# First stage of a hybrid attention and expert block: loads, norm, turns and the first two projection blocks in another order

## The chip, the cores and the metric

One Trainium2 chip; the program runs on one of its cores. The metric is the device time of one execution in microseconds, the median of several runs. The kernel before takes 971.28 us (median of 3 runs, 970.77 to 971.62).

## The reference

The input is a stream of 1024 frames of width 1024 behind 16 learned meta tokens (48 empty slots ahead of them are masked out). What the change touches is the first lines of the layer:

```python
u = _rms_norm(h, attn_norm_g)             # x * rsqrt(mean(x*x) + eps) * g, for 16 meta tokens + 1024 frames
z = u @ w_in + b_in                       # 512 q, 128 k, 128 v, 512 pool, 2 x 1024 gate columns
ya = _swa_sink_attention(q, k, v, sinks, rel_bias) @ w_attn_out   # chunks of 64, 2 chunks + meta as keys, bias by distance
yp = _pool_mixer(p, valid, pool_w, pool_scale) @ w_pool_out       # running means over 2, 4, 8, 16 frames
h = h + (sigmoid(gz[0]) * ya + sigmoid(gz[1]) * yp) @ w_o
h = h + _hier_moe(_rms_norm(h, ffn_norm_g), ...)                  # 16 experts, 2 per token
return _rms_norm(h, final_norm_g)
```

All is float32.

## The kernel before

Every engine has a program written out by hand in program order, and semaphores join them. The products are made in three passes: a value is split into `hi` (rounded, on ScalarE) and `lo` (the remainder, on VectorE), and `product` (L442 to L448) adds hi x hi, hi x lo and lo x hi in one PSUM bank. A weight block `raw` of 128x1024 is split into `w_hi` (`round_block`, L715) and `w_lo` (`keep_lo`, L991), in two slots.

**First stage.** SyncE's queue loads in this order: the constants, the eight 128-row tiles of x (`x_in`; the parameters after the fourth), the meta tokens, weight blocks 0 and 1, and small tables (L319 to L337). Then it waits for `rel_sb` (L341), stores the 8x272 table of distance biases 64 times to DRAM (`rel_scratch`, L342), waits for that (L343), and reads it back with twelve skewed loads into `bias` (L348, L351). Only then does `load_blocks` (L354) bring weight block 2 and the rest.

ScalarE squares and sums each tile (L724, L730) and the meta tokens (L733), and takes roots (L726, L735). VectorE makes means and inverse roots in two groups of four tiles, `inverse_root` (L982), and scales each tile into `u_tok` (L1002, L1023). TensorE, after 40 transposes of the identity (L418), turns `u_tok` by 128x128 tiles, four to a step and eight steps to a half of the frames (L429); ScalarE makes `u_hi` of each step (L744) and VectorE `u_lo` (L1010). Then come the meta tokens and the matmul for the bias table (L435, L440). All 17 pieces of `u_hi` and `u_lo` and `rel_sb` must be there (L451 to L453) before the first product.

**Projection.** `project(n, s)` (L455) makes block n of ten: 8 slices k, each 3 column groups c (352, 344 and 344 columns, PSUM banks 3s to 3s+2) and 3 products, so 72 matmuls. ScalarE and VectorE read the banks into `z` (L759, L1045), and then split weight block n+2 into the slot that is free. GpSimd clears `q_bd` (L1371), mixes the four pool blocks once blocks 0 to 3 are read (`pool_a`, `pool_b`, L1379 to L1384), and after block 9 stages keys and queries (L1393 to L1406). Attention, which uses `bias` first at L1054 and L1063, the gates, the output product and the experts follow in this order.

Of the kernel before, what the change touches and what calls it, by code (L numbers as in the profile page):

```python
# [30 lines left out]
ACT = mybir.ActivationFunctionType  # L31
# [75 lines left out]
def build(nc, A, out):  # L107
    ctx = ExitStack()
    with ctx:
# [28 lines left out]
        junk = at("junk", [P, D], F32, T0)  # L138

# [95 lines left out]
        def bk(i):  # L235
# [17 lines left out]
        u_scaled, u_turned, u_hi_ready, u_lo_ready = sem("u_scaled"), sem("u_turned"), sem("u_hi_ready"), sem("u_lo_ready")  # L253
        proj_done, proj_read0, proj_read1 = sem("proj_done"), sem("proj_read0"), sem("proj_read1")
# [5 lines left out]
        q_ready, v_ready, k_ready, k_meta_ready, q_zeroed = (  # L260
            sem("q_ready"), sem("v_ready"), sem("k_ready"), sem("k_meta_ready"), sem("q_zeroed"))
# [56 lines left out]
        def _(sp):  # L318
            sp.dma_start(cst[:], A["consts"]).then_inc(consts_in, 16)  # L319
            for i in range(4):  # L320
                sp.dma_start(x_in[:, i, :], A["x"][i]).then_inc(x_loaded[i], 16)
            sp.dma_start(par[:], A["params"]).then_inc(params_in, 16)
            for i in range(4, TT):
                sp.dma_start(x_in[:, i, :], A["x"][i]).then_inc(x_loaded[i], 16)
            sp.dma_start(meta_in[:], A["meta"]).then_inc(meta_loaded, 16)

# [12 lines left out]
            sp.wait_ge(rel_copied, 1)  # L341
            sp.dma_start(rel_d.ap().rearrange("q h n -> h q n"), bc(rel_sb[:], 1, CHUNK)).then_inc(rel_stored, 16)  # L342
            sp.wait_ge(rel_stored, 16)  # L343
            for ver in range(3):
                for g in range(NKV):
                    rows = slice(64 * g, 64 * g + 64)
                    band0 = g * NQT * RELS + REL0 - CHUNK
                    sp.dma_start(bias[rows, ver, :, 0:2 * CHUNK],  # L348
                                 bass.AP(rel_d, band0, [[NHEADS * RELS - 1, CHUNK], [RELS, NQT], [1, 2 * CHUNK]])).then_inc(bias_in, 16)
                    meta0 = g * NQT * RELS + REL0 + PAD - CHUNK * (ver + 1)  # L350
                    sp.dma_start(bias[rows, ver, :, 2 * CHUNK:KEYS],  # L351
                                 bass.AP(rel_d, meta0, [[NHEADS * RELS - 1, CHUNK], [RELS, NQT], [1, META]])).then_inc(bias_in, 16)
# [56 lines left out]
        def _(pe):  # L409
# [3 lines left out]
            pe.wait_ge(consts_in, 16)  # L413
# [7 lines left out]
            n = 0  # L421
            for hf in range(2):
                for i in range(4):
                    pe.wait_ge(u_scaled, 4 * hf + i + 1)
                for k in range(KT):
                    after(pe, u_hi_ready, n - 3)
                    after(pe, u_lo_ready, n - 3)
                    for i in range(4):
                        last = nc.tensor.transpose(bk(4 + n % 4)[:, i * P:(i + 1) * P],  # L429
                                                   u_tok[:, 4 * hf + i, k * P:(k + 1) * P], ident)  # L430
                    last.then_inc(u_turned, 1)
                    n += 1
            pe.wait_ge(meta_scaled, 1)
            for k in range(KT):
                last = nc.tensor.transpose(bk(2)[:, k * META:(k + 1) * META], meta_u[:, k * P:(k + 1) * P],  # L435
                                           cst[0:META, C_ID:C_ID + META])
            last.then_inc(u_turned, 1)

            pe.wait_ge(relw_in, 32)
            mm(bk(3)[0:NHEADS, 0:RELS], rel_w[:], rel_oh[:], start=True, stop=True).then_inc(rel_mm, 1)  # L440
# [10 lines left out]
            pe.wait_ge(u_hi_ready, 17)  # L451
            pe.wait_ge(u_lo_ready, 17)
            pe.wait_ge(rel_copied, 1)  # L453

            def project(n, s):  # L455
                pe.wait_ge(blk_hi, n + 1)
                pe.wait_ge(blk_lo, n + 1)
                after(pe, proj_read0, n - 1)
                after(pe, proj_read1, n - 1)
                for k in range(KT):  # L460
                    w = (u_hi[:, k, :], u_lo[:, k, :])
                    for c in range(3):
                        last = product(bk(3 * s + c)[:, 0:WIDE[c + 1] - WIDE[c]], s, k, w, slice(WIDE[c], WIDE[c + 1]),
                                       k == 0, k == KT - 1)
                last.then_inc(proj_done, 1)

            pairs(pe, NPROJ, project)
# [156 lines left out]

            pe.wait_ge(any_ready, 1)
# [86 lines left out]
        def _(act):  # L712
# [8 lines left out]
            for i in range(4):  # L721
                act.wait_ge(x_loaded[i], 16)
                after(act, sumsq, i)
                fn(junk[:], x_in[:, i, :], ACT.Square, accum_out=st[:, 0, i:i + 1]).then_inc(sumsq, 1)  # L724
            act.wait_ge(ms_ready, 1)
            fn(st[:, 2, 0:4], st[:, 1, 0:4], ACT.Sqrt).then_inc(rt_ready, 1)  # L726
            for i in range(4, TT):
                act.wait_ge(x_loaded[i], 16)
                act.wait_ge(sumsq, i)
                fn(junk[:], x_in[:, i, :], ACT.Square, accum_out=st[:, 0, i:i + 1]).then_inc(sumsq, 1)  # L730
            act.wait_ge(meta_loaded, 16)
            act.wait_ge(sumsq, TT)
            fn(junk[0:META, :], meta_in[:], ACT.Square, accum_out=st[0:META, 0, TT:TT + 1]).then_inc(sumsq, 1)  # L733
            act.wait_ge(ms_ready, 2)
            fn(st[:, 2, 4:TT], st[:, 1, 4:TT], ACT.Sqrt)  # L735
            fn(st[0:META, 2, TT:TT + 1], st[0:META, 1, TT:TT + 1], ACT.Sqrt).then_inc(rt_ready, 1)

            act.wait_ge(consts_in, 16)
            act.wait_ge(params_in, 16)
            n = 0  # L740
            for hf in range(2):
                for k in range(KT):
                    act.wait_ge(u_turned, n + 1)
                    fn(u_hi[:, k, META + hf * HALF:META + (hf + 1) * HALF], bk(4 + n % 4), ACT.Copy, scale=par[:, G_A + k:G_A + k + 1]).then_inc(u_hi_ready, 1)  # L744
                    n += 1
                round_block(hf, 1)
            act.wait_ge(meta_ready, 1)
            fn(u_hi[:, :, 0:META], meta_g[:], ACT.Copy).then_inc(u_hi_ready, 1)
            act.wait_ge(rel_mm, 1)
            fn(rel_sb[:], bk(3)[0:NHEADS, 0:RELS], ACT.Copy).then_inc(rel_copied, 1)  # L750
# [115 lines left out]
            def sumsq_h(i):  # L866
                act.wait_ge(h_ready, i + 1)
                act.wait_ge(sumsq, TT + 1 + i)
                fn(junk2[:], h[:, i, :], ACT.Square, accum_out=st[:, 0, i:i + 1]).then_inc(sumsq, 1)
                act.wait_ge(ms_ready, 3 + i)  # L870
                fn(st[:, 2, i:i + 1], st[:, 1, i:i + 1], ACT.Sqrt).then_inc(rt_ready, 1)
# [84 lines left out]
            for n, (a, b) in enumerate(LAST_GROUPS):  # L956
# [4 lines left out]
                act.wait_ge(ms_ready, 3 + TT + n)  # L961
# [6 lines left out]
        def _(dve):  # L968
# [28 lines left out]
            dve.wait_ge(sumsq, 4)  # L997
            mean_sq((0, 4)).then_inc(ms_ready, 1)
            dve.wait_ge(rt_ready, 1)
            inverse_root((0, 4))  # L1000
            for i in range(4):
                v.tensor_scalar(u_tok[:, i, :], x_in[:, i, :], st[:, 3, i:i + 1], None, ALU.mult).then_inc(u_scaled, 1)  # L1002
            dve.wait_ge(consts_in, 16)
            dve.wait_ge(params_in, 16)
            n = 0

            def u_lo_step(hf, k, n):
                dve.wait_ge(u_hi_ready, n + 1)
                cols = slice(META + hf * HALF, META + (hf + 1) * HALF)
                v.scalar_tensor_tensor(out=u_lo[:, k, cols], in0=bk(4 + n % 4), scalar=par[:, G_A + k:G_A + k + 1],  # L1010
                                       in1=u_hi[:, k, cols].bitcast(F32), op0=ALU.mult, op1=ALU.subtract).then_inc(u_lo_ready, 1)

            dve.wait_ge(sumsq, TT + 1)
            mean_sq((4, TT))
            mean_sq((TT, TT + 1), META).then_inc(ms_ready, 1)
            dve.wait_ge(rt_ready, 2)
            inverse_root((4, TT))
            inverse_root((TT, TT + 1), META)
            v.tensor_scalar(meta_u[:], meta_in[:], st[0:META, 3, TT:TT + 1], None, ALU.mult).then_inc(meta_scaled, 1)
            for k in range(KT // 2):  # L1020
                u_lo_step(0, k, k)
            for i in range(4, TT):
                v.tensor_scalar(u_tok[:, i, :], x_in[:, i, :], st[:, 3, i:i + 1], None, ALU.mult).then_inc(u_scaled, 1)  # L1023
            for k in range(KT // 2, KT):
                u_lo_step(0, k, k)
            keep_lo(0, 0)
            for k in range(KT):
                u_lo_step(1, k, KT + k)
# [511 lines left out]
```

## Time and profile before

| | |
|---|---|
| median of 3 runs | 971.28 us |
| the profiled execution | 972.29 us, its span 970.2 us |
| mean granted TensorE clock | 0.935 |
| TensorE busy | 841.6 us, 87% of the span |
| VectorE, ScalarE, GpSimd busy | 447.7, 387.4, 194.3 us |
| DMA traffic | 143.79 MB, mean 148 GB/s |

Times in the rows are microseconds from the start of the span unless marked ns. PE is TensorE's matmul, PEld its weight load, DVE VectorE, ACT ScalarE, POOL GpSimd, SPq SyncE's DMA queue. "L12" is line 12 of the kernel; where the same line stands for many pieces, the tile's name tells them apart. A granted clock of 1.00 is the full 2.4 GHz, 0.50 is 1.2 GHz.

### The profile page before, as it was taken

Reading aid. Unit: us, or ns where it says so; the run is one execution under the profiler, and the core shown is the slowest. Engines: PE = TensorE matmul, PEld = TensorE weight load, DVE = VectorE, ACT = ScalarE, POOL = GpSimd, SP = SyncE. Lnnn points to the kernel's source line nnn. Section 1 sums busy time; section 2 is a strip of 40 time slices with the busy share of each in tenths; the row PEclk is TensorE's granted clock in tenths of the full one; section 3 lists DMA queues with packets and bytes.
Section 4 is the critical chain, followed back from the end, with each engine's and each line's share of the span. In section 5 each row is a group of like instructions: output and inputs, shape, how many; then the busy total and the mean of one; then the engine's idle time right before and its main releaser. Section 6 shows DMA issues by size and latency. Waiting matters only on the chain.

```text
span 970.2 us, 14322 instructions
## 1 busy us (share of the span) xinstructions
PE 841.6 (87%) x4247; PEld 703.5 (73%) x4248; DVE 447.7 (46%) x721; ACT 387.4 (40%) x623; POOL 194.3 (20%) x245
## 2 busy tenths in 40 slices
PE   4789999999999999999979998759989899999600
PEld 4689998687777777588868887747777688778400
DVE  3611222443243333255563222654677756666368
ACT  6411113564555554221132111124577556556322
POOL 0002922011011100000000000021443334344180
PEclk8899999999999999999999999688999999999955
DMA  6141111122112111643302121065789977876284
GB/s 251 21 127 44 44 43 44 43 87 87 52 77 86 65 65 66 270 167 130 141 33 98 76 87 44 1 229 183 282 303 366 340 267 264 290 290 240 107 346 173
DMA packets 42885, 143.79 MB, mean 148 GB/s; under 512 B 5944, under 2 KB 8152, under 8 KB 42856
## 3 DMA queue, kind: packets, MB, share of 16 engines
q1 hardware_dynamic: 30168, 96.74, 28.0%
q0 software_dynamic: 7056, 25.69, 7.1%
q10 hardware_dynamic: 5632, 20.97, 5.7%
q8 instruction: 17, 0.28, 0.1%
q14 instruction: 12, 0.10, 0.0%
HBM read 113.48 MB, written 29.92 MB: 148 GB/s over the span
## 4 chain that ended last, share of the span: by engine, by line
PE 72%; DVE 11%; DMA 7%; ACT 4%; issue 4%; SPq 1%; ACTq 1%; POOL 0%; POOLq 0%; DVEq 0%
PE bank L446 12%; PE bank L447 12%; PE bank L448 12%; PE bank L652 6%; PE bank L654 5%; PE bank L653 5%; PE bank L598 3%; PE bank L600 3%; PE bank L599 3%; DMA ew_raw<-w_gu 3%; PE bank L496 2%; PE bank L646 2%; PE bank L613 2%; DMA rel_scratch<-rel_sb 1%; DVE h L1339 1%
## 5 line engine op out<-in xcount | busy, mean ns | idle before, releaser
L446 PE MATMUL bank<-u_hi,w_hi 128*128 128x512 f32 (+2 forms) x496 | 182.9, 369 | 6.9 <-DVE w_lo L994 2.9
L447 PE MATMUL bank<-u_lo,w_hi 128*128 128x512 f32 (+2 forms) x496 | 180.5, 364 | 0.0
L448 PE MATMUL bank<-u_hi,w_lo 128*128 128x512 f32 (+2 forms) x496 | 179.3, 362 | 0.0
L1286 DVE TENSOR_TENSOR ew_lo<-ew_raw,ew_hi 128x1024 f32 (+1 forms) x96 | 112.3, 1221 | 35.2 <-ACT ew_hi L903 35.1
L903 ACT ACTIVATE ew_hi<-ew_raw 128x1024 f32 (+1 forms) x96 | 94.6, 1054 | 39.2 <-DVE idx L1275 26.1
L446 PEld LDWEIGHTS bank<-u_hi,w_hi 128*128 128x128 f32 x496 | 94.8, 191 | 19.0 <-ACT z L759 3.1
L994 DVE TENSOR_TENSOR w_lo<-raw,w_hi 128x1024 fp32r<-128x1024 f32 x34 | 47.8, 1405 | 127.2 <-ACT w_hi L718 127.1
L448 PEld LDWEIGHTS bank<-u_hi,w_lo 128*128 128x128 f32 x496 | 94.8, 191 | 11.1
L447 PEld LDWEIGHTS bank<-u_lo,w_hi 128*128 128x128 f32 x496 | 94.9, 191 | 10.0
L652 PE MATMUL bank<-ew_hi,x_hi 128*128 x192 | 82.1, 427 | 12.6 <-DVE x_lo L1290 11.2
L653 PE MATMUL bank<-ew_lo,x_hi 128*128 x192 | 78.8, 410 | 0.0
L654 PE MATMUL bank<-ew_hi,x_lo 128*128 x192 | 78.4, 409 | 0.0
L1423 POOL COPY idx_s<-idx 128x1 int32 (+1 forms) x25 | 12.4, 496 | 307.6 <-DVE idx L1275 304.2
L718 ACT ACTIVATE w_hi<-raw 128x1024 fp32r<-128x1024 f32 x34 | 36.0, 1058 | 57.2 <-PE bank L448 26.9
L652 PEld LDWEIGHTS bank<-ew_hi,x_hi 128*128 128x128 f32 x192 | 38.4, 200 | 24.0 <-issue 16.1
L598 PE MATMUL bank<-wo_hi,mix_hi 128*128 128x512 f32 x128 | 51.1, 399 | 4.9 <-DVE wo_lo L1150 4.9
L1401 POOL COPY q_bd<-z 64x256 f32 (+1 forms) x32 | 23.5, 735 | 146.7 <-PE bank L496 145.6
L599 PE MATMUL bank<-wo_lo,mix_hi 128*128 128x512 f32 x128 | 50.7, 396 | 0.0
L600 PE MATMUL bank<-wo_hi,mix_lo 128*128 128x512 f32 x128 | 50.7, 396 | 0.0
L1418 POOL TENSOR_TENSOR spare<-spare 128x1 f32<-128x1 f32 x49 | 18.5, 378 | 148.9 <-ACT y_sb L923 132.4
L759 ACT ACTIVATE z<-bank,par 128x352 f32 (+3 forms) x20 | 9.9, 547 | 92.8 <-PE bank L448 92.8
L799 ACT ACTIVATE sig<-bank,par 128x512 f32<-128x512 f32 x32 | 22.0, 687 | 61.6 <-PE bank L448 61.4
(230 smaller groups left out, 1555.6 us busy)
## 6 DMA issues: line engine op xcount, KB each, us to landing
ew_raw<-w_gu SPq DMA_DIRECT2D x64, 512.0 KB, 5.7
raw<-w_seq SPq DMA_DIRECT2D x34, 512.0 KB, 3.3
ew_raw<-w_d SPq DMA_DIRECT2D x32, 512.0 KB, 7.4
sig_scratch<-sig ACTq DMA_DIRECT2D x16, 512.0 KB, 2.7
sig<-sig_scratch ACTq DMA_DIRECT2D x8, 1024.0 KB, 5.0
y_g<-y_scratch SPq DMA_DIRECT2D x8, 1024.0 KB, 12.0
x_in<-x SPq DMA_DIRECT2D x8, 512.0 KB, 8.2
wo_raw<-w_o SPq DMA_DIRECT2D x1, 4096.0 KB, 15.0
```

Source lines behind the costliest of these rows:

```text
L446: mm(dst, wh, hi[:, cols], start=first, stop=False)
L447: mm(dst, wh, lo[:, cols], start=False, stop=False)
L448: return mm(dst, wl, hi[:, cols], start=False, stop=last_)
L598: mm(dst, mix_hi[:, k, tok], wo_hi[:, k, cols], start=k == 0, stop=False)
L599: mm(dst, mix_hi[:, k, tok], wo_lo[:, k, cols], start=False, stop=False)
L600: last = mm(dst, mix_lo[:, k, tok], wo_hi[:, k, cols], start=False, stop=k == KT - 1)
L652: mm(dst, hi, wh, start=first, stop=False)
L653: mm(dst, hi, wl, start=False, stop=False)
L654: return mm(dst, lo, wh, start=False, stop=last_)
L903: fn(out_, ew_raw[:, c, :], ACT.Copy).then_inc(ew_hi_ready, 1)
L994: v.tensor_tensor(w_lo[:, s, :], raw[:, s, :], w_hi[:, s, :].bitcast(F32), ALU.subtract).then_inc(blk_lo, 1)
L1286: v.tensor_tensor(w[1], ew_raw[:, c, :], w[0].bitcast(F32), ALU.subtract).then_inc(ew_lo_ready, 1)
```

## The change

**Loads.** x0, x1, the identity alone (a new `ident_in`), the meta tokens, x2, x3, weight block 0, the parameters, block 1, x4 to x7, the small tables, the other constants. The store and the twelve loads of the bias tables go to GpSimd's queue, behind the clearing of `q_bd` and ahead of the pool mixing; SyncE goes straight on to weight block 2.

**Norm.** The meta tokens are first. The statistics come in three groups: (meta, x0, x1), (x2, x3) and (x4 to x7). VectorE squares x1; ScalarE all others, and its table for roots is loaded by a root ahead of the first square.

**Products.** `w_hi` and `w_lo` of both first blocks are made before the first product. TensorE then runs column group 0 (frames of the first half alone) of blocks 0 and 1 together, slice by slice, as `u_hi` and `u_lo` of that slice come, with the turns of the first half's later slices between; then groups 1 and 2 of block 0 in the same way with the turns of the second half; then groups 1 and 2 of block 1. The other eight blocks are as before.

```diff
 SyncE
-            sp.dma_start(cst[:], A["consts"]).then_inc(consts_in, 16)
...
+            load_x(0)
+            load_x(1)
+            sp.dma_start(cst[:, C_ID:C_ID + P], A["consts"][:, C_ID:C_ID + P]).then_inc(ident_in, 16)
             sp.dma_start(meta_in[:], A["meta"]).then_inc(meta_loaded, 16)
+            load_x(2)
+            load_x(3)
...
             load_block(A["w_seq"][0], 0, 0)
+            sp.dma_start(par[:], A["params"]).then_inc(params_in, 16)
             load_block(A["w_seq"][1], 1, 1)
+            for i in range(4, TT):
+                load_x(i)
...
-            sp.wait_ge(rel_copied, 1)
-            sp.dma_start(rel_d.ap()...).then_inc(rel_stored, 16)
-            sp.wait_ge(rel_stored, 16)
-            for ver in range(3): ... (12 loads of bias)
 TensorE
+            pe.wait_ge(meta_scaled, 1)
...
+            pe.wait_ge(u_scaled, 4)
+            for k in range(4):
+                turn_u(0, k, 4 + k)
+            for n in range(2):
+                pe.wait_ge(blk_hi, n + 1)
+                pe.wait_ge(blk_lo, n + 1)
+            pe.wait_ge(meta_hi_ready, 1)
+            pe.wait_ge(meta_lo_ready, 1)
+            for k in range(KT):
+                pe.wait_ge(u_hi_ready, k + 1)
+                pe.wait_ge(u_lo_ready, k + 1)
+                if k + 4 < KT:
+                    turn_u(0, k + 4, 4 + k)
+                for s in range(2):
+                    proj_part(s, k, 0)
+            pe.wait_ge(relw_in, 32)
+            mm(bk(5)[0:NHEADS, 0:RELS], rel_w[:], rel_oh[:], start=True, stop=True).then_inc(rel_mm, 1)
+            pe.wait_ge(u_scaled, TT)
+            turn_u(1, 0, 6)
+            turn_u(1, 1, 7)
...
+            for k in range(KT):
+                pe.wait_ge(u_hi_ready, KT + k + 1)
+                pe.wait_ge(u_lo_ready, KT + k + 1)
+                if k + 2 < KT:
+                    turn_u(1, k + 2, 6 + k % 2)
+                for c in (1, 2):
+                    last = proj_part(0, k, c)
+            last.then_inc(proj_done, 1)
             pe.wait_ge(rel_copied, 1)
+            for k in range(KT):
+                for c in (1, 2):
+                    last = proj_part(1, k, c)
+            last.then_inc(proj_done, 1)
 ScalarE (behind the first group's squares and root)
+            square_x(2)
+            square_x(3)
...
+            round_block(0, 1)
+            round_block(1, 1)
+            square_x(4)
...
             act.wait_ge(meta_ready, 1)
+            fn(u_hi[:, :, 0:META], meta_g[:], ACT.Copy).then_inc(meta_hi_ready, 1)
+            for k in range(KT):
+                u_hi_step(0, k, 4 + k % 4)
+                if k in (1, 3, 5):
+                    square_x(5 + k // 2)
+                if k == 6:
+                    act.wait_ge(ms_ready, 3)
+                    fn(st[:, 2, 5:TT + 1], st[:, 1, 5:TT + 1], ACT.Sqrt).then_inc(rt_ready, 1)
             act.wait_ge(rel_mm, 1)
...
+            for k in range(KT):
+                u_hi_step(1, k, 6 + k % 2)
 VectorE (behind the second group's statistics)
+            scale_x(2)
+            scale_x(3)
+            keep_lo(0, 0)
...
+            keep_lo(1, 1)
+            for k in range(KT):
+                u_lo_step(0, k, 4 + k % 4)
+                if k == 5:
+                    dve.wait_ge(sumsq, 8)
+                    mean_sq((5, TT + 1)).then_inc(ms_ready, 1)
+                if k == 6:
+                    dve.wait_ge(rt_ready, 3)
+                    inverse_root((5, TT + 1))
+                    scale_x(4)
+                    scale_x(5)
+            scale_x(6)
+            scale_x(7)
+            for k in range(KT):
+                u_lo_step(1, k, 6 + k % 2)
 GpSimd
-            pool.wait_ge(u_lo_ready, 2 * KT + 1)
             g.memset(q_bd[:], 0.0).then_inc(q_zeroed, 1)
+            pool.wait_ge(rel_copied, 1)
...
+            g.dma_start(rel_d.ap().rearrange("q h n -> h q n"), bc(rel_sb[:], 1, CHUNK)).then_inc(rel_stored, 16)
+            pool.wait_ge(rel_stored, 16)
+            for ver in range(3):
+                for gg in range(NKV):
...
+                    g.dma_start(bias[rows, ver, :, 0:2 * CHUNK], ...).then_inc(bias_in, 16)
...
+                    g.dma_start(bias[rows, ver, :, 2 * CHUNK:KEYS], ...).then_inc(bias_in, 16)
```

## Rows read from the trace of the kernel before

**Rows 1.** The page: shares of the chain by engine, and weight-block loads.
```profile
PE 72%; DVE 11%; DMA 7%; ACT 4%; issue 4%; SPq 1%; ACTq 1%; POOL 0%; POOLq 0%; DVEq 0%
raw<-w_seq SPq DMA_DIRECT2D x34, 512.0 KB, 3.3
```

**Rows 2.** Timeline of SyncE's queue: start, duration, line, transfer, count.
```profile
0.73 0.39 SPq L319 DMA_DIRECT2D cst<-consts  x1
...
37.78 0.34 SPq L342 DMA_DIRECT2D rel_scratch<-rel_sb  x1
50.47 0.69 SPq L348 DMA_DIRECT2D bias<-rel_scratch  x1
...
59.50 79.98 SPq L331 DMA_DIRECT2D raw<-w_seq  x10
```

**Rows 3.** Timeline, all engines, first product and around block 2's start.
```profile
37.97 0.63 PE L446 MATMUL bank<-u_hi,w_hi 128*128 128x352 f32 x1 [1.74 <-DVE u_lo L1033]
...
39.27 0.49 PE L447 MATMUL bank<-u_lo,w_hi 128*128 128x344 f32 x1
...
39.55 0.49 PE L448 MATMUL bank<-u_hi,w_lo 128*128 128x344 f32 x1
...
65.36 0.63 PE L446 MATMUL bank<-u_hi,w_hi 128*128 128x352 f32 x1 [2.88 <-DVE w_lo L994]
```

**Rows 4.** Windows: stretch, length, PE, PEld, DVE, ACT, POOL busy, clock, DMA.
```profile
24.40:27.40 3.00, 2.46 (x12) 2.06 (x10) 3.00 (x6) 2.26 (x4) 0.00 (x0) 0.50 0.00 0
28.70:36.20 7.50, 6.15 (x42) 4.00 (x42) 7.50 (x11) 5.71 (x9) 0.00 (x0) 1.00 0.01 2
62.30:65.40 3.10, 0.22 (x3) 0.07 (x1) 1.62 (x2) 2.71 (x4) 0.00 (x0) 0.95 0.34 139
65.40:78.60 13.20, 13.20 (x75) 13.20 (x76) 1.32 (x2) 0.17 (x1) 0.00 (x0) 0.88 0.23 81
78.60:90.00 11.40, 11.40 (x73) 11.40 (x73) 1.80 (x2) 1.94 (x3) 0.00 (x0) 1.00 0.13 47
```

**Rows 5.** Timeline of the norm and the turns, all engines.
```profile
5.41 1.06 ACT L724 ACTIVATE junk<-x_in 128x1024 f32<-128x1024 f32 x1 [3.40 <-DMA x_in<-x]
6.37 0.18 ACT L724 ACTIVATION_READ_ACCUMULATOR junk<-x_in 128x1 f32 x1
...
8.01 1.06 ACT L724 ACTIVATE junk<-x_in 128x1024 f32<-128x1024 f32 x1 [1.46 <-DMA x_in<-x]
...
11.75 1.28 ACT L726 ACT_TABLE_LOAD   x1
...
14.30 2.74 DVE L1002 TENSOR_SCALAR u_tok<-x_in,st 128x1024 f32<-128x1024 f32 x4
...
17.18 3.65 PE L429 MATMUL bank<-cst,u_tok 128*128 128x128 f32 x16 [7.12 <-DVE u_tok L1002]
...
28.71 2.60 PE L429 MATMUL bank<-cst,u_tok 128*128 128x128 f32 x16 [1.85 <-DVE u_lo L1010]
...
31.60 5.34 DVE L1010 SCALAR_TENSOR_TENSOR u_lo<-bank,par,u_hi 128x512 fp32r<-128x512 f32 x8
...
33.15 2.66 ACT L744 ACTIVATE u_hi<-bank,par 128x512 fp32r<-128x512 f32 x4 [1.11 <-PE bank L429]
...
37.72 1.22 DVE L994 TENSOR_TENSOR w_lo<-raw,w_hi 128x1024 fp32r<-128x1024 f32 x1
```

**Rows 6.** Timeline of GpSimd's pool mixing and staging, and of VectorE beside it.
```profile
91.16 1.92 POOL L1379 TENSOR_TENSOR pool_a<-z 128x1039 f32<-128x1039 f32 x1 [52.34 <-ACT z L759]
...
126.28 3.39 DVE L994 TENSOR_TENSOR w_lo<-raw,w_hi 128x1024 fp32r<-128x1024 f32 x1 [1.24 <-ACT w_hi L718]
...
159.68 0.34 POOL L1393 COPY k_sl<-z 128x16 f32<-128x16 f32 x2 [30.93 <-ACT z L759]
```

**Rows 7.** GpSimd's gathers in the experts, by source line: ns min/median/max, and landing.
```profile
L1427 POOL DMA_INDIRECT xg<-u_scratch,idx_s x25: 977/1803/2054, 646.1 to 894.6; - x25
...
DMA to landing us min/median/max: 4.1/8.3/10.2
```

More of the change, by code:

```diff
@@ L420, in _, with turn_u @@
             keep_warm(WARM)
-            n = 0
-            for hf in range(2):
+            def turn_u(hf, k, b):
                 for i in range(4):
[L424 to L440, printed above, removed]
+                    last = nc.tensor.transpose(bk(b)[:, i * P:(i + 1) * P],
+                                               u_tok[:, 4 * hf + i, k * P:(k + 1) * P], ident)
+                last.then_inc(u_turned, 1)
             def product(dst, s, k, wk, cols, first, last_):
@@ L457, in project @@
                 pe.wait_ge(blk_lo, n + 1)
-                after(pe, proj_read0, n - 1)
-                after(pe, proj_read1, n - 1)
+                pe.wait_ge(proj_read0, n - 1)
+                pe.wait_ge(proj_read1, n - 1)
                 for k in range(KT):
-                    w = (u_hi[:, k, :], u_lo[:, k, :])
                     for c in range(3):
-                        last = product(bk(3 * s + c)[:, 0:WIDE[c + 1] - WIDE[c]], s, k, w, slice(WIDE[c], WIDE[c + 1]),
-                                       k == 0, k == KT - 1)
+                        last = proj_part(s, k, c)
                 last.then_inc(proj_done, 1)
-            pairs(pe, NPROJ, project)
+            with pe.Fori(1, NPROJ // 2) as r:
+                for s in range(2):
+                    project(r * 2 + s, s)
             def gate_half(f, s, c):
@@ L718, in round_block, with square_x @@
                 fn(w_hi[:, s, :], raw[:, s, :], ACT.Copy).then_inc(blk_hi, 1)
-            for i in range(4):
+            act.wait_ge(st_ready, 1)
+            fn(st[:, 2, 0:1], st[:, 1, 0:1], ACT.Sqrt)
+            squares = [0]
+            def square_x(i):
                 act.wait_ge(x_loaded[i], 16)
-                after(act, sumsq, i)
-                fn(junk[:], x_in[:, i, :], ACT.Square, accum_out=st[:, 0, i:i + 1]).then_inc(sumsq, 1)
-            act.wait_ge(ms_ready, 1)
-            fn(st[:, 2, 0:4], st[:, 1, 0:4], ACT.Sqrt).then_inc(rt_ready, 1)
@@ L727, in _ @@
[L727 to L733, printed above, removed]
+                after(act, sumsq, squares[0])
+                fn(junk[:], x_in[:, i, :], ACT.Square, accum_out=st[:, 0, i + 1:i + 2]).then_inc(sumsq, 1)
@@ L739, in _ @@
+            round_block(0, 1)
+            round_block(1, 1)
+            square_x(4)
             act.wait_ge(params_in, 16)
[L740 to L746, printed above, removed]
-            act.wait_ge(meta_ready, 1)
@@ L1005, in _ @@
[L1005 to L1025, printed above, removed]
@@ new lines, in scale_x, with u_lo_step @@
+            def scale_x(i):
+                v.tensor_scalar(u_tok[:, i, :], x_in[:, i, :], st[:, 3, i + 1:i + 2], None, ALU.mult).then_inc(u_scaled, 1)
+            def u_lo_step(hf, k, b):
+                dve.wait_ge(u_hi_ready, hf * KT + k + 1)
+                cols = slice(META + hf * HALF, META + (hf + 1) * HALF)
+                v.scalar_tensor_tensor(out=u_lo[:, k, cols], in0=bk(b), scalar=par[:, G_A + k:G_A + k + 1],
+                                       in1=u_hi[:, k, cols].bitcast(F32), op0=ALU.mult, op1=ALU.subtract).then_inc(u_lo_ready, 1)
@@ L1037, in _ @@
+            scale_x(6)
+            scale_x(7)
+            for k in range(KT):
+                u_lo_step(1, k, 6 + k % 2)
+            dve.wait_ge(u_lo_ready, 2 * KT)
+            dve.wait_ge(meta_lo_ready, 1)
             v.memset(z[:, ZK:ZV + 1, 0:PAD], 0.0)
```

109 lines of the change are left out of this document (66 added, 43 removed).

## The prediction

> **What bounds the kernel now.** I read the shares of the chain of waits first, then the queue that issues the loads, then the timeline and the windows of the first 90 us. The chain is 72% TensorE [rows 1], so over most of the span only fewer or faster matmuls would help. The exception is the start. The first product runs at 37.97 us, and it waited for the last remainder of u [rows 3]. SyncE's queue stores the bias table at 37.78, reads it back from 50.47 and issues weight block 2 only at 59.50 [rows 2]. Blocks 0 and 1 end at 62.3 [rows 4], and block 2's first product comes at 65.36 [rows 3]. That is a hole of 3.1 us, and the block behind it takes 13.2 us at a mean clock of 0.88 where the next takes 11.4 at 1.00 [rows 4]: another 1.8. From 78.6 on, where block 2 ends, TensorE does not stop, and nothing there is changed but waits whose counts are renumbered. So the working is one comparison: when does block 2 end now? The rest should move as one piece. A full-clock product costs 11.4 / 72 = 0.158 us; one at 1.2 GHz costs 39.55 - 39.27 = 0.28, or 0.29 [rows 3, 4].
>
> **Part by part: the front.** x0 is issued first, at about 0.73, and lands as a lone block does, in 3.3 us [rows 1, 2], at 4.0 instead of 5.41. x1 follows 1.3 to 2.6 us later (5.41 to 8.01 is the only close pair shown, behind a larger queue [rows 5]); I take 5.7. Identity and meta are 128 KB more: meta at about 6.5. The two 1.28 us table loads at the start become one, ahead of the data; the one at 11.75 leaves the path [rows 5]. A square is 1.06 and 0.18 for reading its sum [rows 5]: x0 until 5.3 and meta from 6.5 to 7.8. VectorE's fused square of x1 has no row: between 0.7 (the scaling of one tile, 2.74 / 4) and 2.4 (twice the two-input pass of 1.22) [rows 5]; I take 1.2, nearest in operands. It ends by 8.1 even at the upper end, so the meta square covers nearly all of it. Mean, root and inverse take some 1.5 us: the table load ended at 13.03 with the root behind it, and the scaling began at 14.30 [rows 5]. So 9.3; meta (as wide as a tile, 0.7) and two tiles (2 x 0.68) scaled give 11.4. x2 and x3 are squared meanwhile. Their statistics 1.5, two tiles 1.4, then w_lo of block 0 (1.2): 15.5. Meta's three small passes 1.1, w_lo of block 1 (1.2): 17.8. One u_lo (0.67 = 5.34 / 8 [rows 5]): **first product at 18.5**, 19.5 us sooner. The identity lands some 2 us later than the constants did, so the 40 transposes end near 12, still ahead of the meta turn's need at 15.5. At 15.5 the cover would be gone only after 3 us more.
>
> **The first loop.** Queued behind VectorE's new waits (for eight squares at slice 5, for the root at slice 6) are the scalings of x4 to x7, and TensorE's second half waits for those. VectorE's own work from 17.8: eight u_lo 5.3, statistics 1.2, four scalings 2.7, so 27.1 at the earliest. ScalarE has eight u_hi (0.67 each [rows 5]) and three squares of 1.25 between them from about 16.4, 9.1 us to 25.5, and slices 2, 4 and 6 of u_lo wait for a square each; I add 2.4: u_tok complete at **29.5**. TensorE's 48 products (7.6) and four turns (2.60 / 4 = 0.65 each [rows 5], 2.6) are 10.2 from 18.5 and end at 28.7, beside this.
>
> **The second loop.** Two turns (1.3) and one u_hi and u_lo behind them, with the rel copy: 3.2 us, 32.7. Then 48 products and six turns, 7.6 + 3.9 = 11.5: 44.2. VectorE and ScalarE need 0.67 a slice against TensorE's 1.6, so TensorE bounds it. Block 1's last 48 products: 7.6, **51.8**. Block 2's weights are not late: its load waits for w_lo of block 0 at 15.5 on a queue that no longer holds the bias tables; ScalarE and VectorE read block 0 and split it behind 44.2: three passes of about 1.2, by about 48, ahead of 51.8.
>
> **The clock.** TensorE now waits at about 12 to 14, at 18, at 29 and at 32. In the trace of before it ran at 0.50 in 24.4 to 27.4 after such a wait, and at 1.00 all through 28.7 to 36.2 with PE busy 6.15 of 7.5 us [rows 4]. One low stretch cost 1.8 us where TensorE was the bound [rows 4]. I count two in the TensorE-bound part (none to four): 3.6, so blocks 0 and 1 end at 55.4.
>
> The Trainium skill, page "TensorE: Matmul & The Clock Gate", section "HAM oscillation — how this bites in real kernels", describes matmul groups separated by waits that fall back to the low clock in each round. Read strictly it makes the loops run low throughout; the window from 28.7 to 36.2 speaks against it, the one from 24.4 to 27.4 for it. That is the second rival.
>
> **The tail end of the stage.** Block 2: 11.4, ending at **66.8** against 78.6: 11.8 us gained. GpSimd now carries the bias tables, and its pool mixing stands behind them. rel_sb is ready near 32, the store takes the 12.7 it took (37.78 to 50.47 [rows 2]): 44.6. Mixing can start at 91.16 - 11.8 = 79.4. Its wait of 30.93 us ahead of the staging at 159.68 is further cover [rows 6]. One of the twelve loads costs GpSimd between 0.7 (SyncE's issue [rows 2]) and 4.1 (two gathers at the slowest, 2.054 each, since a load has 256 pieces and a gather 128 rows [rows 7]); I take 2, nearest to the gather as the same engine issues it: 24 us, done near 69. Even 12 x 4.1 = 49 ends at 94, 15 late, inside 30.9. Cost nothing.
>
> The Trainium skill, "SBUF — State Buffer", section "SBUF: two separate sides", says that a GpSimd DMA is held while VectorE runs a two-port pass, 3.1 us instead of 0.62. VectorE's w_lo of 3.39 beside GpSimd's mixing against 1.22 alone [rows 5, 6] shows that the two do hold each other up; no row here shows a DMA held. At 3.1 the twelve would take an estimated 37 us and the sum stands.
>
> **The sum.** 972.29 (the profiled execution; its span is 970.2, and it lies 1.01 over the median) - 11.8 = 960.5; less 1.0 for the median: **959.5**. No low stretch gives 3.6 more: 955.9. Four of them and a front 1.5 us later (x1 2.6 after x0, slower statistics) give 5.1 less: 964.6.
>
> **Rivals.**
> 1. *One loop runs at the low clock.* 48 products x 0.13 = 6.2, six turns x 0.26 (3.65 / 4 against 0.65 [rows 5]) = 1.6; less the 1.8 already counted: 6.0 late, 965.5. For it: the stretch at 24.4. Against: the one at 28.7.
> 2. *Both loops low.* The first then takes 48 x 0.29 + 4 x 0.91 = 17.5 for 11.0, 6.5 late; with the second's 7.8 less 3.6: 10.7, and 970.2, no change.
> 3. *The change doesn't do what it says in the front:* VectorE, busy 7.5 of 7.5 us in the window at 28.7 [rows 4], stays the bound, and the first blocks end where they did. Only the hole goes: 3.1 + 1.8 = 4.9, 966.4. Against it: the products no longer wait for the second half's eight u_lo.
> 4. *Slower: GpSimd becomes the bound.* The mixing takes 37.6 (91.16 to 159.68 - 30.93 [rows 6]) and must start by 110.3 to be through at 147.9. From 44.6 that leaves 65.7 us, 5.5 for each load; past (65.7 + 11.8) / 12 = 6.5 each the kernel is slower than before. If the queue were held for the full 8.3 us to landing [rows 7], mixing would end at 182 against 159.7: 22 slower, 993.5. Against it: the gathers are issued in 1.0 to 2.1 us, and four times that is needed.
>
> **How the numbers follow.** Chances: the forecast 0.75, rival 1 0.09, rival 2 0.03, rival 3 0.05, rival 4 0.05, something unnamed 0.03 (divided between the sides). The range of 8 in 10 takes the forecast's own 955.9 to 964.6 and rivals 1 and 3: 955.5 to 966.5. A measurement of this kernel tells 0.2%, 1.9 us, from no change. Faster: 0.75 + 0.09 + 0.05 + 0.01 = 0.90; same 0.04; slower 0.06.
>
> **What would show it.** A first product near 18.5; block 2 beginning without a wait at 55 to 56 and every later block shifted by 11 to 13 us; SyncE's queue without a stretch that waits for rel_sb; GpSimd's twelve loads 1 to 4 us apart and its staging not late. Wrong would be: windows of 0.50 clock for most of 18 to 44, scaled tiles 4 to 7 well past 30, or a wait on `pooled` or `k_sl` at the start of attention.

## The result, and the profile after

The changed kernel takes 955.02 us (median of 4 runs, 953.08 to 956.5) where the kernel before takes 971.45 beside it: a ratio of 0.983, 95% interval 0.981 to 0.985, 16.4 us faster. The forecast was 959.5 in a range of 955.5 to 966.5: the direction was right, the gain was forecast at 11.8, and the time lies 0.5 us under the range. The page after, its first lines and its chain (which answer to [rows 1]):

```profile
span 953.8 us, 14329 instructions
PE 836.4 (88%) x4247; PEld 699.7 (73%) x4248; DVE 450.4 (47%) x724; ACT 384.1 (40%) x621; POOL 206.4 (22%) x258
PE 75%; DVE 11%; DMA 5%; issue 4%; ACT 4%; ACTq 1%; POOL 0%; SPq 0%; DVEq 0%; POOLq 0%
```

TensorE is busy 5.2 us less in a span that is 16.4 shorter, so 11.2 us of what went are waiting; VectorE and ScalarE are within 3.3 us of before, GpSimd has 12.1 more. The loads' queues, SyncE's and then GpSimd's timeline (for [rows 2]):

```profile
9.25 0.44 SPq L346 DMA_DIRECT2D pool_w<-pool_w  x1
16.08 50.08 SPq L336 DMA_DIRECT2D raw<-w_seq  x5
```
```profile
31.30 1.05 POOL L1431 DMA_DIRECT2D rel_scratch<-rel_sb  x1 [29.63 <-ACT rel_sb L786]
44.68 0.68 POOL L1437 DMA_DIRECT2D bias<-rel_scratch  x1 [12.33 <-DMA rel_scratch<-rel_sb]
45.35 0.62 POOL L1440 DMA_DIRECT2D bias<-rel_scratch  x1
...
51.42 0.61 POOL L1440 DMA_DIRECT2D bias<-rel_scratch  x1
74.88 1.92 POOL L1450 TENSOR_TENSOR pool_a<-z 128x1039 f32<-128x1039 f32 x1 [22.84 <-ACT z L797]
...
143.40 0.34 POOL L1464 COPY k_sl<-z 128x16 f32<-128x16 f32 x2 [30.93 <-ACT z L797]
```

Weight block 2 is issued from 16.08 on instead of 59.50. GpSimd issues a load of the tables in 0.61 to 0.68 us, waits another 22.8 us before it can mix, and stages at 143.40, 16.28 us earlier than in [rows 6], behind the same wait of 30.93. TensorE's timeline (for [rows 3, 5]):

```profile
14.78 1.97 PE L419 MATMUL bank<-cst,u_tok 128*128 128x128 f32 x16 [1.20 <-DVE u_tok L1044]
18.73 0.62 PE L419 MATMUL bank<-cst,u_tok 128*128 128x128 f32 x4 [1.98 <-DVE u_lo L1049]
19.11 0.41 PE L427 MATMUL bank<-u_hi,w_hi 128*128 128x352 f32 x1
...
29.95 0.62 PE L460 MATMUL bank<-rel_oh,rel_w 32*8 32x272 f32 x2
30.50 1.09 PE L419 MATMUL bank<-cst,u_tok 128*128 128x128 f32 x8
32.81 0.63 PE L419 MATMUL bank<-cst,u_tok 128*128 128x128 f32 x4 [1.22 <-DVE u_lo L1049]
34.22 0.60 PE L419 MATMUL bank<-cst,u_tok 128*128 128x128 f32 x4
35.60 0.60 PE L419 MATMUL bank<-cst,u_tok 128*128 128x128 f32 x4
```

and its windows (columns as in [rows 4]): the low stretch, the second loop, block 1's last part, block 2, block 3.

```profile
20.20:23.60 3.40, 3.40 (x16) 3.33 (x15) 2.05 (x4) 2.83 (x6) 0.00 (x0) 0.51 0.22 84
...
32.80:43.20 10.40, 10.39 (x74) 10.30 (x75) 6.11 (x10) 4.13 (x6) 0.00 (x0) 1.00 0.50 54
43.20:50.70 7.50, 7.50 (x49) 7.50 (x49) 1.83 (x4) 1.94 (x3) 6.02 (x10) 1.00 0.58 151
50.70:62.40 11.70, 11.70 (x76) 11.70 (x75) 1.80 (x2) 1.94 (x3) 1.34 (x3) 1.00 0.27 72
62.40:73.80 11.40, 11.40 (x74) 11.40 (x73) 1.80 (x2) 1.94 (x3) 0.00 (x0) 1.00 0.12 46
```

From 18.7 on to the end of block 2 TensorE waits once, 1.22 us. The first product comes 18.9 us sooner, but only 16.3 arrive at the end of block 2: eleven turns, the bias table's matmul, that wait and a low stretch (a time at half the granted clock, here 20.2 to 23.6) now stand between the products, and they take more than the hole and the two low stretches of the kernel before. (Besides the one behind the hole, block 0 had one there too: from its first product at 37.97 to its read at 51.16 are 13.2 us, where block 1 took 11.3.) ScalarE reads block 2 at 62.41 in one and, in the kernel before, at 78.69:

```profile
62.41 0.99 ACT L797 ACTIVATE z<-bank,par 128x352 f32 x2 [9.69 <-PE bank L429]
```
```profile
78.69 0.99 ACT L759 ACTIVATE z<-bank,par 128x352 f32 x2 [13.11 <-PE bank L448]
```

16.28 of the spans' 16.4 us are there by then. That the rest agrees to 0.1 is partly luck, for its length differs by several us between executions, as the next section shows.

### The profile page after: what moved, and what is told of

The parts are those of the page before. It is cut to its first block, busy times and chain, and to the rows that moved or that the text cites. A ratio compares the mean times of both kernels' runs of the same rounds, so it can differ in the third digit from the quotient of the medians.

```text
span 953.8 us, 14329 instructions
## 1 busy us (share of the span) xinstructions
PE 836.4 (88%) x4247; PEld 699.7 (73%) x4248; DVE 450.4 (47%) x724; ACT 384.1 (40%) x621; POOL 206.4 (22%) x258
## 4 chain that ended last, share of the span: by engine, by line
PE 75%; DVE 11%; DMA 5%; issue 4%; ACT 4%; ACTq 1%; POOL 0%; SPq 0%; DVEq 0%; POOLq 0%
PE bank L427 13%; PE bank L428 13%; PE bank L429 13%; PE bank L677 5%; PE bank L678 5%; PE bank L679 5%; PE bank L622 3%; PE bank L624 3%; PE bank L623 3%; DMA ew_raw<-w_gu 3%; PE bank L520 2%; PE bank L637 2%; ACT ew_hi L941 2%; PE bank L671 2%; DVE h L1395 1%
## 5 line engine op out<-in xcount | busy, mean ns | idle before, releaser
L429 PEld LDWEIGHTS bank<-u_hi,w_lo 128*128 128x128 f32 x496 | 93.9, 189 | 11.2
L677 PE MATMUL bank<-ew_hi,x_hi 128*128 x192 | 80.2, 418 | 14.0 <-DVE x_lo L1346 12.5
L1494 POOL COPY idx_s<-idx 128x1 int32 (+1 forms) x25 | 13.3, 531 | 309.9 <-DVE idx L1331 305.9
L622 PE MATMUL bank<-wo_hi,mix_hi 128*128 128x512 f32 x128 | 51.8, 404 | 4.9 <-DVE wo_lo L1205 4.9
L679 PEld LDWEIGHTS bank<-ew_hi,x_lo 128*128 128x128 f32 x192 | 37.9, 197 | 8.4
```

The costliest lines, as they stand in the source:

```text
L429: return mm(dst, wl, hi[:, cols], start=False, stop=last_)
L622: mm(dst, mix_hi[:, k, tok], wo_hi[:, k, cols], start=k == 0, stop=False)
L677: mm(dst, hi, wh, start=first, stop=False)
L679: return mm(dst, lo, wh, start=False, stop=last_)
```

## The experiments

**How they are read.** Behind block 2 nothing was changed, but that part is not equally long in every execution: from ScalarE's read of block 2 to the end of the span it took 891.5 us in the kernel before and 891.4 in the changed one, and 886.0 to 895.6 in the other profiled runs below. Medians of four to ten runs therefore blur a microsecond or two, and the kernel before had medians of 971.45 to 976.0 on the chips used. So each experiment is read by the start of ScalarE's read of block 2, called **R2**, beside its time. What makes the later part vary was not studied.

**1. Undo one part: the tables back on SyncE's queue.**

```diff
 SyncE, ahead of load_blocks
+            sp.wait_ge(rel_copied, 1)
+            sp.dma_start(rel_d.ap()...).then_inc(rel_stored, 16)
+            sp.wait_ge(rel_stored, 16)
+            (the 12 loads of bias)
```

> The changed kernel with one part undone: the store and the twelve loads of the bias tables are back on SyncE's queue, ahead of weight block 2. If the queue is worth what it was worth in the old order (a hole of 3.1 us and a low stretch of 1.8, 4.9 together), this is 4.9 slower than the changed kernel, 11.5 faster than the kernel before. My theory: TensorE now finishes blocks 0 and 1 at 50.8, but the tables are no earlier than TensorE lets them (rel_sb near 31, store to 44, loads to 52.6), so block 2 is issued near 52.9, split by 58.5 and starts near 59: a hole of 8.2 and 1.8 of low clock, 10.0 slower than the changed kernel, 6.4 faster than the one before.

Measured: 964.17 us beside 972.5 (ratio 0.992, 0.988 to 0.995), 8.3 faster than before, 5.0 to 11.3 by the interval: the time leaves out the 11.5 of the first theory only just, and does not settle the matter alone. R2 is 71.27. Its queue, TensorE and windows:

```profile
42.67 0.69 SPq L357 DMA_DIRECT2D bias<-rel_scratch  x1
...
51.02 7.94 SPq L336 DMA_DIRECT2D raw<-w_seq  x4
```
```profile
56.97 0.63 PE L442 MATMUL bank<-u_hi,w_hi 128*128 128x352 f32 x1 [7.29 <-DVE w_lo L1047]
```
```profile
52.00:62.50 10.50, 5.54 (x20) 5.57 (x21) 2.94 (x3) 2.88 (x4) 0.00 (x0) 0.51 0.57 200
```

The hole is 7.3, and block 2 takes 71.27 - 56.97 = 14.3 in place of 11.6: together 10.0, the sum that my theory had. Its parts were off by 0.9 each way, and that they cancel is luck: the hole was forecast at 8.2 and the low stretch at 1.8; they are 7.3 and 2.7, for the clock fell inside the hole and stayed low for 5.5 us of products.

**2. This part alone, in the kernel before** (the same lines off SyncE's queue and behind `q_zeroed` on GpSimd's).

> The kernel before with this part alone: the bias tables on GpSimd's queue. Both theories: the hole at 62.3 goes and the low stretch behind it, 4.9 us faster than before, 966.5. If GpSimd's loads cost what the gathers cost (2 us each) the pool mixing still starts with block 3; if they were held by VectorE the staging at 159.7 would come late. Together with the run that undoes this part: if the two parts simply add, this gain and that one make 16.4; I expect 4.9 + 6.4 = 11.3, so that 5 us are gained only by both together.

Measured: 966.02 beside 972.5 (0.992, 0.990 to 0.995), R2 74.17: 4.5 us sooner, of 4.9 expected. GpSimd takes the same 0.62 us to issue a load. So the queue is worth 4.5 in the old order and 10.0 in the new, and 5.5 us are had by both together only. (The R2 of these three profiles give less, 16.3 - 7.4 - 4.5 = 4.4, since the changed kernel's first product came 0.8 later than in the first experiment, 19.11 against 18.29, and its first low stretch cost 0.25 more.) The reason is in two times: with the new front and the old queue, block 1 ends 12.8 us sooner than in the kernel before (56.97 - 7.29 = 49.7 against 65.36 - 2.88 = 62.5 [rows 3]), but block 2's load is issued only 8.5 sooner (51.02 against 59.50).

**3. The new front without products beside the turns.**

```diff
-            for k in range(KT):            # turns and products of slice k in turn
...
+            for k in range(KT):
+                (wait for the bank) turn_u(0, k, 4 + k % 4)
+            mm(bk(5)..., rel_w[:], rel_oh[:], ...)
+            for k in range(KT):
+                (wait for the bank) turn_u(1, k, 6 + k % 2)
+            pe.wait_ge(u_lo_ready, 2 * KT)
+            for s in range(2):
+                for k in range(KT):
+                    for c in range(3):
+                        last = proj_part(s, k, c)
```

> The changed kernel with all pieces of u made ahead of the first product, and blocks 0 and 1 then run whole, one after the other; loads, norm and queues stay. If the earlier front alone makes the gain, this is within 2 us of the changed kernel. If TensorE's time is gained by running products beside the turns: u complete near 38, then 144 products at 0.158 (22.8) and one low stretch, blocks 0 and 1 end at 61 to 62.5 instead of 50.8: 10 to 11.7 slower than the changed kernel, 5 to 6 faster than the one before.

Measured: 970.31 beside 972.5 (0.998, 0.996 to 1.000): no difference that can be told. R2 is 77.02, 14.6 later than the changed kernel and more than I expected. TensorE, VectorE's last pieces of u, and windows:

```profile
26.74 1.06 PE L449 MATMUL bank<-rel_oh,rel_w 32*8 32x272 f32 x2 [6.09 <-DVE u_lo L1040]
27.97 1.97 PE L419 MATMUL bank<-cst,u_tok 128*128 128x128 f32 x8 [0.17 <-DVE u_tok L1035]
...
39.93 0.63 PE L427 MATMUL bank<-u_hi,w_hi 128*128 128x352 f32 x1 [1.76 <-DVE u_lo L1040]
```
```profile
38.08 1.60 DVE L1040 SCALAR_TENSOR_TENSOR u_lo<-bank,par,u_hi 128x512 fp32r<-128x512 f32 x2 [1.14 <-ACT u_hi L749]
```
```profile
24.50:45.50 21.00, 14.42 (x54) 11.58 (x55) 10.62 (x17) 5.88 (x9) 4.34 (x7) 0.51 0.31 41
39.90:54.00 14.10, 14.07 (x74) 14.10 (x75) 1.10 (x5) 0.00 (x0) 7.36 (x12) 0.81 0.34 66
```

The first product is later than in the kernel before (39.93 against 37.97), though the loads, the first statistics and the queue are early. The last scaled tile is not: it is complete at 27.9 in both (25.19 + 2.72 before, 26.51 + 1.41 here), since its statistics wait for squares between the slices. The new front in this form gains nothing; it pays through what TensorE does with it. What I had not priced is the clock: low for 21 us, not 3. And one thing in the edit is not the front's: the second half's turns go to two banks (6 and 7), as in the changed kernel, where the kernel before has four. From their first turn to the last u_lo they take 39.68 - 27.97 = 11.7 us, against 36.94 - 28.71 = 8.2 before [rows 5], so up to 3.5 of the lost time is the two banks and the low clock on them. A version with four banks was not run.

**4. The same with the clock held up** (transposes of the identity in TensorE's waits: 50 behind the first half's turns, 6 behind each of the second's).

> The kernel with all pieces of u ahead of the first product (its block 2 ended at 77.0, with the granted clock at 0.50 from 24.5 to 45.5), now with transposes of the identity in TensorE's waits: 50 behind the first half's turns, 6 behind each turn of the second. It parts the two things that running products beside the turns brings, work in the waits and a clock that stays up. If the clock alone made the loss, this comes to within 2 us of the changed kernel's 60.4. My theory: u complete near 38, 144 products at 0.158 and block 2 at 11.6: block 2 ends near 72.7, 4.3 of the 16.6 us are the clock's and 12.3 are the products run in the waits.

Measured: 967.3 beside 972.3 (0.995, 0.992 to 0.997), R2 72.93, of 72.7 expected. Its windows:

```profile
18.00:38.20 20.20, 17.62 (x149) 15.65 (x147) 14.35 (x27) 11.24 (x20) 1.05 (x1) 1.00 0.33 67
38.20:49.90 11.70, 11.70 (x74) 11.70 (x75) 1.06 (x4) 0.00 (x0) 7.35 (x12) 1.00 0.45 86
```

Against the changed kernel at its best (R2 60.4, next run): 4.1 of the 16.6 us that the third experiment lost are the clock's. The other 12.5 are more than products run in TensorE's waits: here, at full clock and with the filling between the turns, the second half over two banks takes 37.95 - 27.83 = 10.1 us from its first turn to its last u_lo, 1.9 more than over four in the kernel before. That leaves an estimated 10.6 for the products.

**5. The changed kernel again**, on other chips, beside the runs that follow.

> The changed kernel again, beside the next three on the same chip: 16.4 us faster than before by either theory.

> The changed kernel once more, beside the runs of shorter waits on the same chip. Either 60.4 for the end of block 2 (no low stretch in the first loop, as in one profiled run) or 62.4 (one, as in the other).

> The changed kernel beside them: block 2 ends between 60.2 and 62.4, with meta's landing and the low stretch as the two things that set where.

Measured: 955.51 beside 976.0 (0.979, 0.977 to 0.982), 952.26 beside 972.3 (0.979, 0.977 to 0.980) and 954.15 beside 971.73 (0.982, 0.979 to 0.986). That is 20.5, 20.0 and 17.6 us faster than the kernel before beside them, so the 16.4 of the first result was the smallest of four. R2 is 60.37, 60.22 and 60.28, where the first profile had 62.41. TensorE and windows of the first of them:

```profile
17.97 0.63 PE L419 MATMUL bank<-cst,u_tok 128*128 128x128 f32 x4 [1.99 <-DVE u_lo L1049]
...
27.91 0.62 PE L460 MATMUL bank<-rel_oh,rel_w 32*8 32x272 f32 x2
...
30.77 0.63 PE L419 MATMUL bank<-cst,u_tok 128*128 128x128 f32 x4 [1.22 <-DVE u_lo L1049]
```
```profile
18.00:28.00 10.00, 9.86 (x65) 9.31 (x66) 8.37 (x17) 5.53 (x11) 0.00 (x0) 1.00 0.23 90
30.80:41.20 10.40, 10.40 (x74) 10.30 (x75) 6.12 (x12) 4.13 (x6) 0.00 (x0) 1.00 0.50 54
```

The same kernel, the same wait of 1.99 us ahead of the loop, and no low stretch in it. From first product to read of block 0 it takes 41.32 - 18.35 = 22.97 us; with the low stretch it took 43.36 - 19.11 = 24.25. Of the 2.04 us between the two, 0.76 are the start and 1.28 the clock. In the run of the first experiment, which has a low stretch in the first loop and nothing else different there, the same part took 42.29 - 18.29 = 24.00, 1.03 more. **So a low stretch in the first loop costs 1.0 to 1.3, and three of four profiles of the changed kernel have none.** Three more runs have the same TensorE program up to the end of the first loop: experiment 1 and experiment 7 have a low stretch there, experiment 6 has none. That makes three of seven, and what decides between them is not shown.

**6. A longer wait ahead of the second loop** (two squares into scratch on ScalarE ahead of the copy of `rel_sb`).

> The changed kernel with two squares (1.25 each, into scratch) on ScalarE ahead of the copy of rel_sb, so that TensorE's wait ahead of the second loop grows from 1.2 us to 3.7. It prices a low stretch where TensorE is the bound. If a short wait costs only itself: 2.5 slower than the changed kernel and the granted clock stays 1.00 through the second loop. If the wait brings a low stretch, as the prediction counted: 2.5 + 1.6 to 1.8, 4.1 to 4.3 slower.

Measured: 960.29 beside 972.5 (0.986, 0.982 to 0.990), R2 63.39. TensorE and windows:

```profile
32.23 0.84 PE L419 MATMUL bank<-cst,u_tok 128*128 128x128 f32 x4 [2.79 <-DVE u_lo L1052]
```
```profile
28.00:32.30 4.30, 1.50 (x11) 0.96 (x10) 0.97 (x2) 3.42 (x5) 1.05 (x1) 1.00 0.00 0
32.50:35.90 3.40, 3.40 (x16) 3.34 (x15) 0.99 (x2) 0.91 (x2) 0.00 (x0) 0.50 0.52 54
```

The wait grew by 1.57 (2.79 against 1.22), not by 2.5: the squares began while the two turns still ran. R2 is 3.1 over the best; 3.1 - 1.6 = 1.5 is the price of the low stretch that came with the longer wait, near the 1.6 to 1.8 expected. So where TensorE is the bound all through, the prediction's price nearly holds; its count did not. This is one profile, and no other run has this stretch.

**7. The six turns of the second loop made twice** (four more transposes into the same bank ahead of each `turn_u`).

> The changed kernel with each of the six turns of the second loop made twice (four more transposes each into the same bank), where TensorE is the bound. At the 0.65 us a turn that the prediction took from the turns alone: 3.9 slower than the changed kernel. At the 0.44 that the spacing of the second loop's slices shows: 2.6 slower.

Measured: 956.12 beside 976.0, the changed kernel's 955.51 beside it; R2 64.06. Two slices of TensorE:

```profile
33.69 0.60 PE L470 MATMUL bank<-cst,u_tok 128*128 128x128 f32 x4
34.12 0.60 PE L419 MATMUL bank<-cst,u_tok 128*128 128x128 f32 x4
35.51 0.60 PE L470 MATMUL bank<-cst,u_tok 128*128 128x128 f32 x4
```

A slice takes 35.51 - 33.69 = 1.82 instead of 35.60 - 34.22 = 1.38: a turn costs 0.44, 2.6 for six. First product to read of block 0 is 45.02 - 18.23 = 26.79, 3.8 over the 22.97; this run has a low stretch in its first loop too (18.4 to 22.1, clock 0.54), and 1.0 to 1.3 of the 3.8 are its cost. The medians do not show the 2.6; R2 does.

**8. The wait ahead of the first loop filled** (18 transposes of the identity) **and the 40 warm-up transposes taken out.**

> The changed kernel with 18 transposes of the identity in TensorE's wait of 2.0 us between the first four turns and the first product. If this wait is what brings the low stretch from 20.5 to 23.7, the clock stays at 1.00 through the first loop. If a low stretch costs 1.6 to 1.8 here too (the prediction's term), this is 1.6 to 1.8 faster than the changed kernel. My theory: the first loop's end is held by the scaled tiles 4 to 7 (complete at 29.6) as well, so this is 0 to 0.6 faster.

> The changed kernel without the 40 transposes of the identity ahead of the turns. If they only fill time, nothing changes. If they hold the clock up: the first turns and the first slices run at 0.50, longer than now, and the first loop, with TensorE at 17.5 us for it at the low clock against 11.3, ends up to 3 us later: 1 to 3 us slower than the changed kernel.

Measured: 955.93 and 955.65, both beside 976.0 and the changed kernel's 955.51: no difference. R2 is 60.35 and 60.26, no low stretch in either, and none in the changed kernel beside them, so the filling had nothing to remove: it leaves open whether it would prevent one. Without the warm-up the first turns are slower (16 in 3.41 us, 1.97 with it), and it reaches nothing:

```profile
13.90 3.41 PE L417 MATMUL bank<-cst,u_tok 128*128 128x128 f32 x16 [2.99 <-DVE u_tok L1042]
17.85 0.63 PE L417 MATMUL bank<-cst,u_tok 128*128 128x128 f32 x4 [0.54 <-DVE u_lo L1047]
```

TensorE then waits 0.54 us for u_lo where it waited 1.99. My guess of 1 to 3 us was wrong.

**9. Four attempts to go further.** The first has shorter waits (the filling, the square of x7 on VectorE, the first two turns of the second half ahead of the last slice), as below. The second also starts block 0's products before w_lo of block 1 is made. The third is the changed kernel with the meta tokens loaded and squared first, and the fourth is the first with that.

```diff
+            keep_warm(18)
...
+                if k == KT - 1:
+                    pe.wait_ge(u_scaled, TT)
+                    turn_u(1, 0, 6)
+                    turn_u(1, 1, 7)
                 for s in range(2):
                     proj_part(s, k, 0)
```

> The changed kernel with its two waits of TensorE shortened: 18 transposes of the identity behind the first four turns, the square of x7 on VectorE behind slice 1 instead of on ScalarE, and the first two turns of the second half ahead of the last slice of the first loop instead of behind the bias-table matmul. By the trace of the run without a low stretch (block 2 ends at 60.4) the scaled tiles are complete near 27.3 instead of 28.0 and the second loop starts near 29.7 instead of 30.8: block 2 ends at 59.3, about 1.1 us faster than the changed kernel. If VectorE is the bound of the first loop, the square that it takes over costs it 1.2 and the end does not move or is later.

> The kernel with shorter waits, and w_lo of block 1 made behind the first u_lo, so that block 0's first products wait for nothing of block 1 (8 filling transposes in place of 18). The first product comes 1.1 earlier, near 17.2. If the start bounds the first loop, block 2 ends 1.1 earlier than in the kernel with shorter waits. My theory: the second slice's u_lo and the scaled tiles come no earlier, so it is 0 to 0.4 earlier.

> The changed kernel with the meta tokens loaded ahead of x0 and squared ahead of it. If their landing bounds the front, the first group's statistics follow x1's square on VectorE (done at 7.1, or 8.2 where x1 lands late) instead of meta's (7.7 to 9.3): first product near 17.9 where the changed kernel had 18.2 to 19.1, and block 2 ends at 59.9 without a low stretch, near 61 with one. If other work bounds the front, the first product stays at 18.2 to 19.1.

> The variant with shorter waits and the meta tokens first. In that variant meta landed at 7.8, which put its first product at 19.66; from there its second loop started 11.6 us later, 0.8 sooner than in the changed kernel (12.4). With meta first: first product near 17.9, second loop at 29.5, block 2 ends at 59.4 to 59.6, some 0.8 us ahead of the changed kernel at its best and 3 ahead of it with a low stretch.

Measured, each beside the changed kernel of its chip: 952.61 and 953.42 (the changed kernel 952.26), 952.77 and 955.74 (954.15). R2 is 61.23, 61.93, 60.42 and 60.05, where 59.3 (the second 0 to 0.4 sooner than the first), 59.9 and 59.4 to 59.6 were expected: all four came later. The first product came at 19.66, 19.26, 18.41 and 18.56, and this is why, in ScalarE's square of the meta tokens and VectorE's first mean, first with shorter waits, then with meta first in the changed kernel:

```profile
7.82 1.06 ACT L766 ACTIVATE junk<-meta_in 16x1024 f32<-16x1024 f32 x1 [2.48 <-DMA meta_in<-meta]
9.00 0.17 DVE L1021 TENSOR_SCALAR st<-st 128x3 f32<-128x3 f32 x1 [1.85 <-ACT junk L766]
```
```profile
2.87 1.05 ACT L762 ACTIVATE junk<-meta_in 16x1024 f32<-16x1024 f32 x1 [0.65 <-DMA meta_in<-meta]
6.41 1.23 DVE L1039 CUSTOM_DVE_ANT_0 junk_v<-x_in 128x1024 f32<-128x1024 f32 x1 [5.47 <-DMA x_in<-x]
7.75 0.17 DVE L1017 TENSOR_SCALAR st<-st 128x3 f32<-128x3 f32 x1
```

ScalarE's square of the meta tokens, 64 KB and fourth in the queue, began where they landed, anywhere from 6.3 to 8.2 us, and the first mean followed 1.18 behind. In the four profiles of the changed kernel the mean is at 8.46, 7.69, 7.53 and 7.61 and the first product 10.65 or 10.66 later each time: the front is one chain behind that landing. With meta first, x1 bounds it instead, and the first product comes at 18.41, not at the 17.9 that I expected. Whether the late cases are gone two profiles cannot show. The shorter waits brought block 0's read 0.8 us closer to the first product, as worked out; block 2 takes 11.95 there for 11.63 in the changed kernel and block 3 11.08 for 11.40, so R2 hides 0.3 of it, and the 0.8 are whole again behind block 3. The earlier start of block 0 brought nothing: from the first mean to R2 are 52.58 us with it and 52.23 without. No version beats the changed kernel by more than the runs can tell.

## Why the prediction was wrong

**The step that failed** is the clock's term in the sum: "I count two in the TensorE-bound part (none to four): 3.6, so blocks 0 and 1 end at 55.4." 3.6 us were put in; the profile after has one low stretch, in the first loop, which cost 1.3, and three other profiles of the same kernel have none. One costs 1.0 to 1.3 there and 1.5 in the second loop (experiments 5 and 6). With the term left out the forecast reads 51.8 for the end of block 1; it is 50.8, low stretch included, so other terms were too long as well: the turns, taken at 0.65 us and measured at 0.44, made the second loop 0.9 shorter than forecast. The row I took the count from, 24.4 to 27.4 at 0.50, was of a TensorE that worked 13.3 of 20.9 us between 17.1 and 38.0; in the changed kernel it works without a wait from 18.7 to 31.6. That this is why the stretches stayed out is my reading and not shown: with the same work in the first loop, three of seven runs have one there.

Point by point:
- **What bounds the start, and the single comparison:** held. 16.28 of 16.4 us are there when block 2 is read.
- **First product at 18.5:** 19.11, and 18.2 to 18.35 in the other profiles. Sizes inside were off both ways: x1 landed at 6.96 (5.7 forecast) and meta at 7.28 (6.5). VectorE's fused square took 1.22 (1.2 taken).
- **u_tok complete at 29.5:** 29.6 with the low stretch, but 28.0 without; I had added 2.4 for ScalarE's squares between the slices, which is 1.5 too much. In the first result this error and the low stretch cancel, by luck.
- **Turns at 0.65:** 0.44 (experiment 7). The 16 in 2.60 of [rows 5] held pauses, in part for banks, which products now fill. That is 1.3 us in the second loop by the prices; the loop takes 10.5 to 10.6 us for 11.5.
- **Block 1's last part 7.6, block 2 not late, 11.4:** 7.42, not late, 11.63.
- **GpSimd's price:** 0.61 to 0.68 a load for the 2 that I took, just under the lower bound of 0.7, and hidden as said. Rival 4 needed 6.5.
- **Rivals:** rival 1 (one loop low throughout) and 2 did not come in any of the profiles with products beside the turns. Experiment 3 shows a low clock that lasts: 15.4 us with turns alone, and the first 5.6 of products behind them. Rival 3 is refuted: the first blocks end 11.5 us sooner (50.8 against 62.3).
- **The range:** its lower end allowed for the clock alone. With turns at 0.44 and u_tok at 28 it would have reached to an estimated 953.

The sum at R2: the second loop starts as forecast (32.81 for 32.7, the low stretch having taken what the padding gave), then -0.9 for the second loop, -0.2 for block 1, -3.6 for the clock, +0.2 for block 2: 66.8 becomes 62.4.

The rule of the Trainium skill, page "TensorE: Matmul & The Clock Gate", section "HAM oscillation — how this bites in real kernels", tells of short matmul groups with DMA waits of about 3 to 5 us between them, each group starting at the low clock. My strict reading stretched that to any wait, and the two loops are not that case: they have one wait of 2.0 and one of 1.2 us, and a clock of 1.00 through both in three of four profiles. The trace agrees with the page where waits are long: the clock fell in the hole of 7.3 us (experiment 1) and in the wait of 6.1 us of experiment 3. It also fell behind shorter ones, the 2.8 us of experiment 6 and the 2.0 us in three of seven runs. The other rule, of a GpSimd DMA held by a two-port pass of VectorE (the Trainium skill, page "SBUF — State Buffer", section "SBUF: two separate sides"), was not put to the test: the load at 45.35 ran beside VectorE's w_lo (45.33 to 46.56) and took 0.62, like the rest, but w_lo is a pass with two inputs and not the kind that the page speaks of. No run here shows a load beside such a pass.

## What to carry to other kernels

An earlier start of the data pays by what the bounding engine does with it: here the front with all its early loads gained next to nothing (R2 77.0 against 78.7), and with products run in the waits it gained 14.6 to 16.8 us more, of which some 4 are the clock's and an estimated 2 the form of the comparison. Two waits behind one another are not additive: a queue that was worth 4.5 us was worth 10.0 once the engine ahead of it was earlier, so the part that looks small in the old trace is to be kept in the sum of the new one. Read the changed stretch at a mark of its own and in more than one profile before a difference of a microsecond or two is explained. And give a low-clock stretch a chance instead of counting one for each wait: the same program had it in three of seven runs.

## What the runs showed that I had not expected

- One small load (64 KB behind 1.1 MB) landed at 6.3 to 8.2 us in runs with the same order of loads, and the first product moved with it: 7.82 against 6.35 for the square, 19.66 against 18.19 for the product.
- Without the 40 transposes ahead of it TensorE ran its first 16 turns in 3.41 us instead of 1.97 while the granted clock is recorded as 1.00 in that window (13.9 to 17.3): at the start of this execution the record did not tell the speed.
- A hole of 7.3 us cost more than itself and the low stretch of a short one: the clock fell within it and stayed low for 5.5 us of work, 2.7 us lost, against 1.8 behind the hole of 3.1 in the kernel before.
